# First loads of a decoder block in another order, and the first weight split on VectorE

## The chip, the cores and the metric

The kernel runs on one core of a Trainium2 chip. The core has five engines that run side by side and meet only at semaphores: TensorE (PE; its weight loads stand as PEld), VectorE (DVE), ScalarE (ACT), GpSimd (POOL) and SyncE (SP). 16 DMA engines move data between HBM and the on-chip memory. SP and ACT each issue loads to a hardware queue of their own (q1 and q10 in the trace); both queues run on the same 16 DMA engines. The metric is the device time of one launch in microseconds (us), lower is better.

## What is computed

One layer of a decoder block on 512 tokens of width 1024, in float32:

```
ada = silu(c) @ w_ada + b_ada                  # c: one vector of 1024; w_ada: 1024 x 6144
sh1, sc1, g1, sh2, sc2, g2 = split(ada, 6)
h = rms_norm(x, norm_mix_gain) * (1 + sc1) + sh1
proj = h @ w_in                                # 1024 x 7168: q, k, v, g, c_val, c_gate, gate_r, gate_c
ret  = silu(g) * head_group_norm(retention(rotary(q), rotary(k), v), ret_gn_gain)
conv = silu(layer_norm(depthwise_conv31(c_val * sigmoid(c_gate)) + b_dw)) @ w_pw2
x = x + g1 * ((sigmoid(gate_r) * ret + sigmoid(gate_c) * conv) @ w_out)
h = rms_norm(x, norm_ffn_gain) * (1 + sc2) + sh2
x = x + g2 * peer_ffn(h)                       # 8 heads pick 16 of 16384 experts for every token
out = rms_norm(x, final_norm_gain)
```

## The kernel before, in words

Every engine has its program written out by hand, and semaphores tie them together. The tokens lie in NB = 4 blocks of 128; the width of 1024 is KD = 8 pieces of 128, of which HU = 4 make a half.

**Weight units.** The projections run over chunks of 512 output columns, each in two units of 4 x 128 x 512 weights (1 MB), unit 0 first; three units fit on chip at a time (SLOTS). A unit is loaded by SP (line 381), rounded by ACT to a high part `w_hi` (line 629), and POOL takes the difference as a low part `w_lo` (line 492); PE multiplies in three products, high by high, low by high, high by low (lines 877 to 879), 48 of them in a unit. `w_low` counts the low parts that are ready, and PE waits for it at the head of each unit. A unit is loaded into its place again once PE has done with the unit three before.

**What comes ahead of unit 0.** Three strands meet there.

- adaLN: the first third of `ada` (shift and scale of the first sub-layer) is summed by DVE over eight blocks of `w_ada` of 1 MB (128 rows of 8 KB), each times its piece of silu(c) (lines 1128 and 1131; `ada_used` counts the sums). SP loads four blocks ahead and then one after each sum (line 387). PE turns the sums into columns with a vector of ones (line 941), and DVE makes `sh_col` and `sc_col` of them (lines 1147 to 1150).
- x: loaded by ACT's queue in one transfer (line 591), squared and summed by ACT block by block (line 610); DVE makes the variance of all four blocks (line 1112, in `token_variance`), ACT the root, DVE the reciprocal and the scaling of x (line 1140), PE transposes x (line 921) and ACT copies the result out (`xT`, line 637).
- columns: 31 taps of the convolution and six vectors go into the 37 rows of a tile `cols` on 37 partitions (lines 594 to 596), which PE transposes with the identity in `tab`, the tables (line 592). Two subkey tables of 64 KB go the same way (lines 597 and 598).

Then DVE modulates `xT` piece by piece (line 1160), ACT rounds it to `hT_hi` (line 642) and DVE takes the low part (line 1157); the first product needs the first of these.

**Order on the engines.** DVE: sums 0 to 2, the variance (it waits for all four squares), sum 3, the root's reciprocal, four scalings of x, sums 4 to 7, the column operations, modulation, and then 32 sums over quarter blocks of `w_ada` for the other four vectors (line 1173), angles, convolution. ACT: all its loads (lines 591 to 605, with the SiLU of c between), squares, root, copies of `cols`, subkeys and `xT`, `w_hi` of unit 0, eight `hT_hi`, `w_hi` of unit 1 and so on. SP: c, seven adaLN blocks, unit 0, the eighth block, units 1 and 2, then six quarter blocks ahead of each further unit. POOL: four memsets, then the low part of every unit in order. PE: transposes of `cols`, subkeys and x, the adaLN columns, then the units; after four chunks it uses the quarter sums (line 950).

`positions` and the gain `row` (a vector of 1024 broadcast to 128 partitions) are loaded at the end of ACT's first loads (lines 603 and 605). `positions` is used by DVE after the quarter sums; `row` by POOL after the `gate_r` chunks, and its tile is loaded anew with other gains later.

Of the kernel before, what the change touches and what calls it, by code (L numbers as in the profile page):

```python
# [22 lines left out]
ALU = mybir.AluOpType  # L23
ACT = mybir.ActivationFunctionType
F32 = mybir.dt.float32
# [5 lines left out]
P = 128  # L31
# [70 lines left out]
def block_program(nc, x, c, positions, w_ada, b_ada, norm_mix_gain, w_in, ret_gn_gain, w_dw, b_dw,  # L102
# [37 lines left out]
    with ExitStack() as ctx:  # L140
        def sem(name):
            return ctx.enter_context(nc.semaphore(name))
# [127 lines left out]

        tab_in, c_in, x_loaded, b_ada_in, pos_in = (sem(n) for n in ("tab_in", "c_in", "x_loaded", "b_ada_in", "pos_in"))
        cols_in, sub_in, row_in, x_again = (sem(n) for n in ("cols_in", "sub_in", "row_in", "x_again"))
# [38 lines left out]

        jobs = [("cols", 0), ("cols", 1), ("sub", 0)] + [("xT", i) for i in range(2 * NB)] + [("ada_cols", 0)]
        JOB_BANK = {job: n % 4 for n, job in enumerate(jobs)}
# [60 lines left out]
        def _(sp):  # L374
# [20 lines left out]
            sp.dma_start(cond, c.rearrange("a (p j) -> p (a j)", j=KD)).then_inc(c_in, 16)  # L395
            for a in range(KD - 1):
                ada_first(a)
            weight_unit(0)
            ada_first(KD - 1)
            for u in range(1, SLOTS):  # L400
                weight_unit(u)
            done = 0
            for u in range(SLOTS, UNITS):
                while done < min(ADA_QUARTERS, 6 * (u - SLOTS + 1)):
                    ada_quarter(done)
                    done += 1
                weight_unit(u)
                if u == 2 * CH["pw", 1] + 3:
                    job_is_ready(sp, "ret", RET_HEADS - 1, 1)
                    sp.dma_start(x1, x[0].rearrange("(b p) d -> p b d", p=P)).then_inc(x_again, 16)  # L410
# [73 lines left out]
        def _(pool):  # L484
# [22 lines left out]

            for u in range(UNITS):
                low_part(u)
                for n in range(2):  # L510
                    if u == 2 * CH["gate_r", n] + 4:
                        gate_product(n)
                if u == 2 * CH["gate_r", 1] + 5:
                    gain_product(range(NB // 2))
                if u == 2 * CH["gate_r", 1] + 6:
                    gain_product(range(NB // 2, NB))
# [73 lines left out]
        def _(act):  # L590
            act.dma_start(x_in, x[0].rearrange("(b p) d -> p b d", p=P)).then_inc(x_loaded, 16)
            act.dma_start(tab, tables).then_inc(tab_in, 16)
            act.wait_ge(zeroed, 1)
            act.dma_start(cols[0:TAPS, :], w_dw[0, :, 0, :]).then_inc(cols_in, 16)
            for n, v in enumerate((b_dw, conv_ln_gain, conv_ln_bias, norm_mix_gain, b_ada[:, 0:D], b_ada[:, D:2 * D])):
                act.dma_start(cols[TAPS + n:TAPS + n + 1, :], v).then_inc(cols_in, 16)
            act.dma_start(sub_raw[:, 0], peer_subkeys1[0]).then_inc(sub_in, 16)
            act.dma_start(sub_raw[:, 1], peer_subkeys2[0]).then_inc(sub_in, 16)
            act.wait_ge(c_in, 16)
            act.activation(cond, cond, ACT.Silu).then_inc(silu_c, 1)  # L600
            act.wait_ge(zeroed, 3)
            act.dma_start(ada_acc2[0:1, :], b_ada[:, 2 * D:6 * D]).then_inc(b_ada_in, 16)
            act.dma_start(pos_i, positions[0].rearrange("(b p) -> p b", p=P),
                          allow_slow_non_contiguous=True).then_inc(pos_in, 16)
            act.dma_start(row, ret_gn_gain[0].partition_broadcast(P)).then_inc(row_in, 16)
            act.wait_ge(x_loaded, 16)
            for b in range(NB):
                if b:
                    act.wait_ge(sumsq, b)
                act.activation(junk, x_in[:, b], ACT.Square, accum_out=n_s[:, b:b + 1]).then_inc(sumsq, 1)  # L610
# [262 lines left out]
        def _(pe):  # L873
# [64 lines left out]
            pe.wait_ge(ada_used, KD)  # L938
            job_may_start(pe, "ada_cols", 0)
            for m in range(2 * KD):  # L940
                mm = pe.matmul(job_bank("ada_cols", 0)[:, m:m + 1], ada_acc1[:, m * P:(m + 1) * P], ones[:, 0:1],
                               start=True, stop=True)
            mm.then_inc(job_ready, 1)

# [153 lines left out]
        def _(dve):  # L1098
# [42 lines left out]
            for j in range(4, KD):  # L1141
                ada_sum(j)
            for i in range(2):
                job_is_read(dve, "cols", i)
            job_is_ready(dve, "ada_cols", 0)
            ada_cols = job_bank("ada_cols", 0)
            st.inc(dve.tensor_tensor(sh_col, ada_cols[:, 0:KD], colsT[:, :, TAPS + 4], ALU.add))
            st.do(dve.tensor_tensor(sc_col, ada_cols[:, KD:2 * KD], colsT[:, :, TAPS + 5], ALU.add))
            dve.scalar_tensor_tensor(out=sc_col, in0=sc_col, scalar=1.0, in1=colsT[:, :, TAPS + 3],
                                     op0=ALU.add, op1=ALU.mult).then_inc(job_freed("ada_cols", 0), 1)  # L1150
            job_is_read(dve, "ada_cols", 0)
            for n in range(2 * NB):
# [5 lines left out]

            for k in range(KD):
                dve.tensor_scalar(xT[:, k], xT[:, k], sc_col[:, k:k + 1], sh_col[:, k:k + 1],  # L1160
                                  ALU.mult, ALU.add).then_inc(h_full, 1)
                if k:
                    h_low_part(k - 1)
            h_low_part(KD - 1)
# [461 lines left out]
```

## Time and profile before

| | us |
|---|---|
| median of 3 runs | 1861.66 |
| lowest, highest | 1861.14, 1868.58 |
| profiled execution, its own time | 1863.16 |
| its span, first to last instruction | 1861.3 |
| PE busy | 1736.5 (93%) |
| DVE busy | 1467.7 (79%) |
| POOL busy | 923.5 (50%) |
| ACT busy | 641.7 (34%) |
| mean granted TensorE clock | 0.973 |

The profile is of one execution. A page of it gives busy times, 40 equal slices of the span (46.5 us each) with the busy share in tenths, DMA queues and the costliest groups; the trace behind it answers for a stretch, a line or a tile. Every time in a timeline counts from the span's start. An instruction's idle time before it, with what ended it, stands in square brackets. ACTq and SPq are the sequencers of ACT and SP that issue loads: their time is that of the issue, not of the transfer.

### The profile page before, as it was taken

To read this page: it belongs to the slowest core of one execution; us is meant where nothing else is said; L and a number is where in the kernel's file an instruction comes from. 1 tells how busy PE (TensorE), PEld (TensorE's weight loads), DVE (VectorE), ACT (ScalarE), POOL (GpSimd) and SP (SyncE) were. 2 spreads that over 40 slices of the span, in tenths; PEclk is the share of its full clock that TensorE was granted. 3 is DMA by queue.
4 is the path that set the end of the run, shared out by engine and by line. 5 is a ranking of instruction groups with operands and counts; after the bars stand their busy time and mean duration, and the time that the engine had idled before them with its cause. 6 is when DMAs were issued, how large, how long until landed. Compare 5 with 4: busy or idle time off the path is not lost.

```text
span 1861.3 us, 27620 instructions
## 1 busy us (share of the span) xinstructions
PE 1736.5 (93%) x8723; PEld 1531.0 (82%) x8723; DVE 1467.7 (79%) x2464; ACT 641.7 (34%) x879; POOL 923.5 (50%) x555
## 2 busy tenths in 40 slices
PE   1899999989869999999899999999899999999995
PEld 1787888768758899998899999999788888888884
DVE  4679999547653958999979999971688888888887
ACT  3323222352232243332244444433333333333332
POOL 1343444542222267777666666675344444454441
PEclk9799999989979999999899999999999999999998
DMA  8572223211312257877678999997999999999994
GB/s 326 209 288 91 90 92 112 68 46 58 127 53 77 94 192 250 272 243 234 220 255 278 339 342 337 346 344 279 319 350 354 359 346 358 350 358 348 358 355 150
DMA packets 314624, 449.93 MB, mean 242 GB/s; under 512 B 16296, under 2 KB 229544, under 8 KB 313549
## 3 DMA queue, kind: packets, MB, share of 16 engines
q1 hardware_dynamic: 275888, 310.95, 48.8%
q0 software_dynamic: 36864, 134.23, 21.0%
q10 hardware_dynamic: 1822, 4.14, 0.6%
q8 instruction: 24, 0.39, 0.1%
q14 instruction: 26, 0.21, 0.0%
HBM read 396.83 MB, written 52.43 MB: 241 GB/s over the span
## 4 chain that ended last, share of the span: by engine, by line
PE 46%; DVE 12%; issue 2%; DMA 1%; POOL 1%; ACT 0%; DVEq 0%; SPq 0%; ACTq 0%; POOLq 0%
PE ps L877 14%; PE ps L878 14%; PE ps L879 14%; PE ps L1049 5%; DVE gathered L1443 1%; DVE onehot L1428 1%; DVE onehot L1422 1%; DMA tile_raw<-in_peer_uT 1%; DVE pairs L1431 1%; DVE idx_u L1393 1%; DVE idx_u L1388 1%; DVE work L1389 1%; DVE pos_u L1411 0%; POOL tile_lo L520 0%; DVE pos_u L1403 0%
## 5 line engine op out<-in xcount | busy, mean ns | idle before, releaser
L794 ACT ACTIVATE tile_hi<-tile_raw 128x1024 fp32r<-128x1024 f32 x256 | 271.3, 1060 | 729.5 <-PE ps L879 716.9
L520 POOL TENSOR_TENSOR tile_lo<-tile_raw,tile_hi 128x1024 fp32r<-128x1024 f32 x128 | 313.3, 2448 | 189.6 <-ACT tile_hi L794 189.3
L492 POOL TENSOR_TENSOR w_lo<-w_raw,w_hi 128x2048 fp32r<-128x2048 f32 x44 | 205.7, 4675 | 393.5 <-ACT w_hi L629 393.5
L877 PE MATMUL ps<-hT_hi,tile_hi 128*128 128x384 f32 x1024 | 351.0, 343 | 20.5 <-POOL tile_lo L520 17.9
L527 POOL DMA_INDIRECT gathered<-in_peer_v,expert_v x128 | 220.6, 1723 | 280.7 <-DVE ps L1555 244.4
L878 PE MATMUL ps<-hT_lo,tile_hi 128*128 128x384 f32 x1024 | 344.3, 336 | 0.0
L879 PE MATMUL ps<-hT_hi,tile_lo 128*128 128x384 f32 x1024 | 344.2, 336 | 0.0
L877 PE MATMUL ps<-tile_hi,wt_hi 128*128 128x512 f32 x768 | 299.6, 390 | 6.0 <-DVE wt_lo L1536 6.0
L878 PE MATMUL ps<-tile_lo,wt_hi 128*128 128x512 f32 x768 | 299.5, 390 | 0.0
L879 PE MATMUL ps<-tile_hi,wt_lo 128*128 128x512 f32 x768 | 299.4, 390 | 0.0
L877 PEld LDWEIGHTS ps<-hT_hi,tile_hi 128*128 128x128 f32 x1024 | 193.9, 189 | 28.2 <-issue 19.8
L1560 DVE TENSOR_TENSOR tile_lo<-tile_raw,tile_hi 128x1024 fp32r<-128x1024 f32 x128 | 156.9, 1226 | 68.3 <-ACT tile_hi L794 68.3
L878 PEld LDWEIGHTS ps<-hT_lo,tile_hi 128*128 128x128 f32 x1024 | 193.9, 189 | 0.0
L879 PEld LDWEIGHTS ps<-hT_hi,tile_lo 128*128 128x128 f32 x1024 | 193.7, 189 | 0.0
L1443 DVE CUSTOM_DVE_ANT_0 gathered<-gathered,ps 128x1024 f32<-128x1024 f32 x128 | 150.2, 1217 | 36.7 <-DMA gathered<-in_peer_u,expert_u 30.9
L877 PEld LDWEIGHTS ps<-tile_hi,wt_hi 128*128 128x128 f32 x768 | 144.7, 188 | 36.4 <-issue 6.3
L879 PEld LDWEIGHTS ps<-tile_hi,wt_lo 128*128 128x128 f32 x768 | 144.6, 188 | 30.1
L878 PEld LDWEIGHTS ps<-tile_lo,wt_hi 128*128 128x128 f32 x768 | 144.6, 188 | 29.9
L1555 DVE SCALAR_TENSOR_TENSOR ps<-gathered,pairs,ps 128x1024 f32<-128x1024 f32 x128 | 164.2, 1283 | 0.3
L629 ACT ACTIVATE w_hi<-w_raw 128x2048 fp32r<-128x2048 f32 x44 | 84.1, 1914 | 223.7 <-DMA w_raw<-in_w_in 158.0
L1209 DVE SCALAR_TENSOR_TENSOR ps<-glu,colsT,ps 128x512 f32<-128x512 f32 x232 | 153.1, 755 | 0.0
L877 PE MATMUL ps<-w_hi,hT_hi 128*128 128x512 f32 x384 | 150.7, 392 | 0.0
(207 smaller groups left out, 2851.3 us busy)
## 6 DMA issues: line engine op xcount, KB each, us to landing
tile_raw<-in_peer_uT SPq DMA_DIRECT2D x128, 512.0 KB, 5.2
tile_raw<-in_peer_v SPq DMA_DIRECT2D x128, 512.0 KB, 7.4
w_raw<-in_w_in SPq DMA_DIRECT2D x28, 1024.0 KB, 5.1
acts_dram<-acts SPq DMA_DIRECT2D x128, 192.0 KB, 3.8
routes_dram<-stage SPq DMA_DIRECT2D x48, 512.0 KB, 7.1
acts_in<-acts_dram SPq DMA_DIRECT2D x128, 192.0 KB, 7.0
routes_in<-routes_dram SPq DMA_DIRECT2D x64, 384.0 KB, 7.2
ada_q<-in_w_ada SPq DMA_DIRECT2D x32, 512.0 KB, 7.9
```

The lines of the kernel that those rows point to most:

```text
L492: pool.tensor_tensor(w_lo[:, u % SLOTS], w_raw[:, u % SLOTS], w_hi[:, u % SLOTS].bitcast(F32), ALU.subtract).then_inc(w_low, 1)
L520: pool.tensor_tensor(by_k(tile_lo[:, raw % 2]), tile_raw[raw], by_k(tile_hi[:, raw % 2].bitcast(F32)), ALU.subtract).then_inc(tile_low, 1)
L527: pool.indirect_dma_start(out=gathered[slot], out_offset=None, in_=table, in_offset=bass.IndirectOffsetOnAxis(ap=index, axis=0)).then_inc( ...
L794: act.activation(by_k(tile_hi[:, raw % 2]), tile_raw[raw], ACT.Copy).then_inc(tile_high, 1)
L877: pe.matmul(dst, sh, mh, start=start, stop=False)
L878: pe.matmul(dst, sh, ml, start=False, stop=False)
L879: return pe.matmul(dst, sl, mh, start=False, stop=stop)
L1049: mm = pe.matmul(ps[:, t * 2 // GT, t % (GT // 2) * P:(t % (GT // 2) + 1) * P], hot[:, slot, t, K2], hot[:, slot, t, K1], start=True, stop ...
L1209: ins = dve.scalar_tensor_tensor(out=conv[:, t] if tap == TAPS - 1 else bank, in0=glu[:, t, tap:tap + T], scalar=colsT[:, t, tap:tap + 1], ...
L1443: dve.tensor_tensor_reduce(gathered[n], gathered[n], h2_kept, 1.0, 0.0, ALU.mult, ALU.add, dots_now[:, slot:slot + 1]).then_inc(g_free[n], 1)
L1555: dve.scalar_tensor_tensor(out=yacc, in0=gathered[n], scalar=coef[:, bass.ds(four * RAW + j, 1)], in1=yacc, op0=ALU.mult, op1=ALU.add).the ...
L1560: dve.tensor_tensor(by_k(tile_lo[:, raw % 2]), tile_raw[raw], by_k(tile_hi[:, raw % 2].bitcast(F32)), ALU.subtract).then_inc(tile_low, 1)
```

## The change

- ACT's queue starts with the tables, the columns and the subkeys; x follows in four transfers of one block each, each with a semaphore of its own, and ACT's square of a block waits for that block's.
- `positions` and `row` leave ACT's queue. SP loads `positions` after units 1 and 2, and `row` after unit 14.
- SP loads unit 0 after the fourth adaLN block, then the other four blocks, and waits for seven sums ahead of units 1 and 2.
- DVE, not POOL, makes `w_lo` of unit 0, after the eighth sum; POOL starts with unit 1.
- The adaLN columns are made in two halves (a job of eight columns' worth each, shift and scale for four pieces), and DVE starts to modulate the first four pieces after the first half.

```diff
-        tab_in, c_in, x_loaded, b_ada_in, pos_in = (sem(n) for n in ("tab_in", "c_in", "x_loaded", "b_ada_in", "pos_in"))
+        tab_in, c_in, b_ada_in, pos_in = (sem(n) for n in ("tab_in", "c_in", "b_ada_in", "pos_in"))
+        x_loaded = [sem(f"x_loaded{b}") for b in range(NB)]
...
-        jobs = [...] + [("xT", i) for i in range(2 * NB)] + [("ada_cols", 0)]
+        jobs = [...] + [("xT", i) for i in range(2 * NB)] + [("ada_cols", i) for i in range(2)]
...
# SP
-            for a in range(KD - 1):
+            for a in range(KD):
                 ada_first(a)
-            weight_unit(0)
-            ada_first(KD - 1)
+                if a == KD // 2 - 1:
+                    weight_unit(0)
+            sp.wait_ge(ada_used, KD - 1)
             for u in range(1, SLOTS):
                 weight_unit(u)
+            sp.dma_start(pos_i, positions[0].rearrange("(b p) -> p b", p=P),
+                         allow_slow_non_contiguous=True).then_inc(pos_in, 16)
...
                 weight_unit(u)
+                if u == 2 * CH["v", 1]:
+                    sp.dma_start(row, ret_gn_gain[0].partition_broadcast(P)).then_inc(row_in, 16)
...
# POOL
-            for u in range(UNITS):
+            pool.wait_ge(w_low, 1)
+            for u in range(1, UNITS):
                 low_part(u)
...
# ACT
-            act.dma_start(x_in, x[0].rearrange("(b p) d -> p b d", p=P)).then_inc(x_loaded, 16)
             act.dma_start(tab, tables).then_inc(tab_in, 16)
...
             act.dma_start(sub_raw[:, 1], peer_subkeys2[0]).then_inc(sub_in, 16)
+            for b in range(NB):
+                act.dma_start(x_in[:, b], x[0, b * P:(b + 1) * P]).then_inc(x_loaded[b], 16)
             act.wait_ge(c_in, 16)
             act.activation(cond, cond, ACT.Silu).then_inc(silu_c, 1)
...
-            act.dma_start(pos_i, ...)
-            act.dma_start(row, ret_gn_gain[0].partition_broadcast(P)).then_inc(row_in, 16)
-            act.wait_ge(x_loaded, 16)
             for b in range(NB):
+                act.wait_ge(x_loaded[b], 16)
                 if b:
                     act.wait_ge(sumsq, b)
                 act.activation(junk, x_in[:, b], ACT.Square, accum_out=n_s[:, b:b + 1]).then_inc(sumsq, 1)
...
# PE
-            job_may_start(pe, "ada_cols", 0)
-            for m in range(2 * KD):
-                mm = pe.matmul(job_bank("ada_cols", 0)[:, m:m + 1], ada_acc1[:, m * P:(m + 1) * P], ones[:, 0:1], ...)
-            mm.then_inc(job_ready, 1)
+            for n in range(2):
+                job_may_start(pe, "ada_cols", n)
+                for kind in range(2):
+                    for k in range(HU):
+                        m = kind * KD + n * HU + k
+                        mm = pe.matmul(job_bank("ada_cols", n)[:, kind * HU + k:kind * HU + k + 1], ...)
+                mm.then_inc(job_ready, 1)
...
# DVE
             for j in range(4, KD):
                 ada_sum(j)
+            dve.wait_ge(w_high, 1)
+            dve.tensor_tensor(w_lo[:, 0], w_raw[:, 0], w_hi[:, 0].bitcast(F32), ALU.subtract).then_inc(w_low, 1)
...
-            for k in range(KD):
-                dve.tensor_scalar(xT[:, k], xT[:, k], sc_col[:, k:k + 1], sh_col[:, k:k + 1], ...).then_inc(h_full, 1)
-                if k:
-                    h_low_part(k - 1)
+            for n in range(2):
+                own = slice(n * HU, (n + 1) * HU)
+                job_is_ready(dve, "ada_cols", n)
+                # sh_col[:, own] and sc_col[:, own], as lines 1147 to 1150 do for all eight pieces
+                for k in range(n * HU, (n + 1) * HU):
+                    dve.tensor_scalar(xT[:, k], xT[:, k], sc_col[:, k:k + 1], sh_col[:, k:k + 1], ...).then_inc(h_full, 1)
+                    if k:
+                        h_low_part(k - 1)
             h_low_part(KD - 1)
```

## Rows read from the trace of the kernel before

**Rows 1.** The page: PE's busy share in 40 slices, in tenths.

```profile
PE   1899999989869999999899999999899999999995
```

**Rows 2.** PE's waits, whole span: line and releaser, us in total, times, longest.

```profile
PE ps L921 <- DMA cols<-in_b_ada: 33.6, 1, 33.6
...
PE ps L941 <- DVE ada_acc L1131: 10.2, 1, 10.2
```

**Rows 3.** Timeline of the first 62 us: start, duration, engine, line, operation.

```profile
0.76 0.47 ACTq L591 DMA_DIRECT2D x_in<-in_x  x1
...
3.84 0.58 ACTq L596 DMA_DIRECT2D cols<-in_b_ada  x2
...
6.06 6.54 ACTq L603 DMA_DIRECT2D pos_i<-in_positions  x1
...
12.62 13.87 ACTq L605 DMA_DIRECT2D row<-in_ret_gn_gain  x1
...
26.54 1.06 ACT L610 ACTIVATE junk<-x_in 128x1024 f32<-128x1024 f32 x1 [19.33 <-issue]
...
31.26 0.17 DVE L1112 TENSOR_SCALAR n_v<-n_s 128x4 f32<-128x4 f32 x1 [11.29 <-ACT junk L610]
...
34.73 2.74 DVE L1140 TENSOR_SCALAR x_in<-x_in,n_y 128x1024 f32<-128x1024 f32 x4
...
41.65 1.94 ACT L629 ACTIVATE w_hi<-w_raw 128x2048 fp32r<-128x2048 f32 x1
43.67 5.32 POOL L492 TENSOR_TENSOR w_lo<-w_raw,w_hi 128x2048 fp32r<-128x2048 f32 x1 [38.14 <-ACT w_hi L629]
...
51.20 6.98 PE L941 MATMUL ps<-ones,ada_acc 128*128 128x1 f32 x32 [10.24 <-DVE ada_acc L1131]
...
59.00 1.00 DVE L1160 TENSOR_SCALAR xT<-xT,sc_col,sh_col 128x512 f32<-128x512 f32 x2 [0.23 <-DVE sc_col L1149]
...
61.08 0.76 PE L877 MATMUL ps<-hT_hi,w_hi 128*128 128x512 f32 x1 [2.90 <-DVE hT_lo L1157]
```

**Rows 4.** The last four adaLN sums: ns min/median/max, first and last start.

```profile
L1131 DVE SCALAR_TENSOR_TENSOR ada_acc<-ada_w,cond,ada_acc x4: 2347/2350/6396, 37.4 to 44.7; 128x2048 f32<-128x2048 f32 x4
```

**Rows 5.** DMA queues from 18 to 26 us: packets, MB, share of 16 engines.

```profile
q1 hardware_dynamic: 426, 3.10, 94.2%
q10 hardware_dynamic: 425, 0.16, 7.5%
```

**Rows 6.** Windows: length, busy us of five engines, PE clock, DMA share, GB/s.

```profile
0.00:5.00 5.00, 0.00 (x0) 0.00 (x0) 0.00 (x0) 0.00 (x0) 4.46 (x7) 1.00 0.53 197
...
10.00:15.00 5.00, 0.00 (x0) 0.00 (x0) 2.51 (x2) 0.00 (x0) 0.00 (x0) 1.00 1.02 424
...
32.00:34.00 2.00, 0.38 (x2) 0.41 (x3) 1.97 (x3) 0.73 (x2) 0.00 (x0) 1.00 0.06 24
...
51.20:58.20 7.00, 6.98 (x32) 6.89 (x32) 0.00 (x0) 0.00 (x0) 0.00 (x0) 0.50 0.85 318
61.00:66.00 5.00, 4.92 (x12) 3.89 (x13) 5.00 (x10) 2.86 (x5) 0.00 (x0) 0.50 0.01 3
66.00:71.00 5.00, 5.00 (x23) 4.16 (x22) 4.69 (x7) 4.54 (x4) 1.76 (x1) 0.98 0.00 0
```

**Rows 7.** Timeline from 62 to 75 us.

```profile
67.26 3.71 ACT L629 ACTIVATE w_hi<-w_raw 128x2048 fp32r<-128x2048 f32 x2
...
68.00 1.29 DVE L1173 SCALAR_TENSOR_TENSOR ps<-ada_q,cond,ada_acc 128x1024 f32<-128x1024 f32 x1
...
69.24 9.19 POOL L492 TENSOR_TENSOR w_lo<-w_raw,w_hi 128x2048 fp32r<-128x2048 f32 x2 [20.24 <-ACT w_hi L629]
```

**Rows 8.** The sums' tile from 52 to 180 us: ns, first and last start.

```profile
L950 PE MATMUL ps<-ada_acc,ones x16: 590/592/687, 150.6 to 157.3; 128*128 128x512 f32 x16
...
L1173 DVE SCALAR_TENSOR_TENSOR ada_acc<-ada_q,cond,ps x4: 1279/1279/1282, 83.0 to 127.4; 128x1024 f32<-128x1024 f32 x4
```

**Rows 9.** DMA issues: engine, count, size, median us from issue to landing.

```profile
cond<-in_c SPq DMA_DIRECT2D x1, 4.0 KB, 1.7
```

More of the change, by code:

```diff
@@ L309, in block_program @@
         out_ready, out_written = sem("out_ready"), sem("out_written")
-        jobs = [("cols", 0), ("cols", 1), ("sub", 0)] + [("xT", i) for i in range(2 * NB)] + [("ada_cols", 0)]
+        jobs = [("cols", 0), ("cols", 1), ("sub", 0)] + [("xT", i) for i in range(2 * NB)] + [("ada_cols", i) for i in range(2)]
         JOB_BANK = {job: n % 4 for n, job in enumerate(jobs)}
@@ L602, in _ @@
             act.dma_start(ada_acc2[0:1, :], b_ada[:, 2 * D:6 * D]).then_inc(b_ada_in, 16)
-            act.dma_start(pos_i, positions[0].rearrange("(b p) -> p b", p=P),
-                          allow_slow_non_contiguous=True).then_inc(pos_in, 16)
-            act.dma_start(row, ret_gn_gain[0].partition_broadcast(P)).then_inc(row_in, 16)
-            act.wait_ge(x_loaded, 16)
             for b in range(NB):
+                act.wait_ge(x_loaded[b], 16)
                 if b:
@@ L938, in _ @@
             pe.wait_ge(ada_used, KD)
-            job_may_start(pe, "ada_cols", 0)
-            for m in range(2 * KD):
-                mm = pe.matmul(job_bank("ada_cols", 0)[:, m:m + 1], ada_acc1[:, m * P:(m + 1) * P], ones[:, 0:1],
-                               start=True, stop=True)
-            mm.then_inc(job_ready, 1)
+            for n in range(2):
[3 more added lines that the diff above has]
+                        m = kind * KD + n * HU + k
+                        mm = pe.matmul(job_bank("ada_cols", n)[:, kind * HU + k:kind * HU + k + 1],
+                                       ada_acc1[:, m * P:(m + 1) * P], ones[:, 0:1], start=True, stop=True)
+                mm.then_inc(job_ready, 1)
             for kind, n in chunks[:CH["q", 0]]:
@@ L1142, in _ @@
                 ada_sum(j)
+            dve.wait_ge(w_high, 1)
+            dve.tensor_tensor(w_lo[:, 0], w_raw[:, 0], w_hi[:, 0].bitcast(F32), ALU.subtract).then_inc(w_low, 1)
             for i in range(2):
                 job_is_read(dve, "cols", i)
[L1145 to L1151, printed above, removed]
             for n in range(2 * NB):
@@ L1157, in h_low_part @@
                 dve.tensor_tensor(hT_lo[:, k], xT[:, k], hT_hi[:, k].bitcast(F32), ALU.subtract).then_inc(h_low, 1)
-            for k in range(KD):
-                dve.tensor_scalar(xT[:, k], xT[:, k], sc_col[:, k:k + 1], sh_col[:, k:k + 1],
-                                  ALU.mult, ALU.add).then_inc(h_full, 1)
-                if k:
-                    h_low_part(k - 1)
+            for n in range(2):
+                own = slice(n * HU, (n + 1) * HU)
+                job_is_ready(dve, "ada_cols", n)
+                bank = job_bank("ada_cols", n)
+                st.inc(dve.tensor_tensor(sh_col[:, own], bank[:, 0:HU], colsT[:, own, TAPS + 4], ALU.add))
+                st.do(dve.tensor_tensor(sc_col[:, own], bank[:, HU:2 * HU], colsT[:, own, TAPS + 5], ALU.add))
+                dve.scalar_tensor_tensor(out=sc_col[:, own], in0=sc_col[:, own], scalar=1.0, in1=colsT[:, own, TAPS + 3],
+                                         op0=ALU.add, op1=ALU.mult).then_inc(job_freed("ada_cols", n), 1)
+                job_is_read(dve, "ada_cols", n)
+                for k in range(n * HU, (n + 1) * HU):
+                    dve.tensor_scalar(xT[:, k], xT[:, k], sc_col[:, k:k + 1], sh_col[:, k:k + 1],
+                                      ALU.mult, ALU.add).then_inc(h_full, 1)
+                    if k:
+                        h_low_part(k - 1)
             h_low_part(KD - 1)
```

## The prediction

> **What bounds the kernel now.** I read the busy slices first. In the profile of before, PE is busy at nine tenths in nearly every one of the 40 slices but the first, which holds one tenth [rows 1]. The list of PE's waits says the same of this stretch: PE stands 33.6 us for the last of the `cols` loads, and later 10.2 us for the last adaLN sum on DVE [rows 2]. So from the first product of the first weight unit on, PE sets the pace, and what the change does to the time is how much earlier or later that first unit runs. All edits lie before it, or are loads for later.
>
> The timeline of the first 62 us shows what the first product (61.08) waits for [rows 3]. ACT's queue holds two loads whose issue takes long, `pos_i` (6.54 us) and `row` (12.62 to 26.49), and ACT does nothing until 26.54; then it squares four blocks of x at 1.06 us plus a short read, so that DVE's variance comes at 31.26. DVE's program has that variance ahead of the fourth adaLN sum, so five of eight sums lie behind it: one sum, the root, four scalings of x (from 34.73), and four sums (from 37.4), the last of which starts at 44.7 and takes 6.40 us where the others take 2.35 [rows 3, 4]. POOL's split of the first weight unit runs from 43.67 to 48.99, beside that long sum. PE turns the sums into columns from 51.20 for 6.98 us, DVE has its scale and shift at 59.00 and PE starts 2.08 us after that.
>
> **What x waits for after the change.** x no longer leads ACT's queue but comes behind the tables, the columns and the subkeys; `row` and `pos_i` are gone from it. What counts is the landing of x's fourth block, since the variance needs all four. The rows show what sits ahead of it. From 18 to 26 us the two queues moved 426 and 425 packets: a row of one, then a row of the other, whatever their sizes [rows 5]. From 32 to 34 us the DMA share is 0.06, one engine of sixteen, at 24 GB/s [rows 6], and the wait for `cols` ends there, 33.6 [rows 2], though these loads were issued in the first 5 us. I read this as follows: the 31 taps and 6 single vectors, rows of 4 KB, all pass through one engine. The count agrees. On that engine x had 32 rows of 4 KB (131 KB), the tables 8 rows of 5.4 KB (43 KB), `cols` 37 rows (152 KB), and beside them SP sent seven adaLN blocks, 56 rows of 8 KB (459 KB): 785 KB. An engine moves 424/16 = 26.5 GB/s [rows 6], so this takes 29.6 us; the flow starts at 5 - 5 x 197/424 = 2.7 us [rows 6]. That gives 32.3, 1.3 us short of the 33.6 seen. Spread over all engines, x, tables and columns (2.9 MB) at half of the 424 GB/s would have been there 14 us after 2.7.
>
> The same account for after: tables 43, `cols` 152, subkeys 8, x 131, together 334 KB in 93 rows. Row for row, SP sends in that time four adaLN blocks (262 KB), the weight unit now placed behind them (65 KB in 32 rows), and of the blocks 4 to 6, asked for as soon as the sums 0 to 2 are done, between 15 and 24 rows (123 to 197 KB), depending on how many rows ACT's queue moves alone at the start. The sum is 784 to 858 KB, 29.6 to 32.4 us; with 2.7 and the 1.3 that the account lacked, x is complete at 33.6 to 36.4. I take the middle, 35.0. One square with its read is (31.26 - 26.54)/4 = 1.2 us, the others being done by then. **The variance comes at 36.2, 4.9 us later than now.** ACT is free in time, but its freedom is not used.
>
> **The other terms, step by step.**
> - POOL no longer splits the first unit, so the last adaLN sum takes 2.35 and not 6.40: -4.05, since nothing else of DVE's or ACT's changes beside it. (Were its length its own, this term would be 0 and the sum 1865.1.) The sums end at 51.15 + 4.9 - 4.05 = 52.0. Blocks 4 to 6 have landed by then; block 7 is asked for after the fourth sum, near 39, and needed at 49.6.
> - The split on DVE has no row of this shape. The bounds are DVE's own 128x2048 operation, 2.35 us, and POOL's 5.32 [rows 3, 4]. I take 2.35, the same engine and size. It lies in the 3.5 us in which PE makes the first half of the columns (6.98/2), so it costs nothing; at 5.32 it would delay the first half by 1.8. It waits for `w_hi` of that unit, now at 41.65; that moves by 4.9, to end at 48.5, ahead of 52.0.
> - Two halves of columns: DVE starts modulating at 52.05 + 3.5 + 0.8 = 56.4, and its first high and low part are ready 2.08 later, at 58.4, before PE is done with the second half, 52.05 + 6.98 = 59.0. So PE goes straight on. The gap of now, 58.2 to 61.08, goes: -2.9. The later half adds three small operations, 0.7 us, to DVE's run, which only the second weight unit sees.
> - PE's clock: it is granted at half, 1.2 GHz, while PE makes the columns and in the first 5 us of unit 0 (12 products from 61 to 66, against 23 in the next 5 us at full) [rows 6]. Twelve products at 0.42 instead of 0.22 cost 2.4 us. The level was full again near 66.2, 15.0 us after PE resumed at 51.20. I let it come as long after 52.05, at 67.0: 8.0 us of unit 0 at half, 19 products, 3.8 us: +1.4. (With the rise where it is now, 17 products, +1.0.)
> - Second unit: POOL's low part ends at 69.24 + 9.19/2 = 73.8, 14.8 after modulation starts [rows 3, 7]; after the change 56.4 + 14.8 + 0.7 = 71.9. PE needs it at 59.0 + 48 x 0.225 + 3.8 = 73.6. Covered by 1.7; beyond that a faster clock gives nothing.
> - SP: units 1 and 2 are asked for at seven sums, about 49.6, and ACT comes to unit 1 after all parts of h, at 67.26 now [rows 7], near 65 then; hidden. `pos_i` on SP stands before the adaLN quarters: at its 6.54 us they are asked for at 57 instead of 52, and DVE turns to them near 66 (68.00 now [rows 7]). Even 13.87 us more (the issue of `row`) would only eat slack: the quarter sums end near 128.7 and PE uses them at 150.6 [rows 8]. `row` behind unit 14 is read much later. Zero.
> - ACT: four issues of x (0.47 each [rows 3]) stand before the SiLU of c, and delay it by about 2 us. DVE's first three sums take 6 us and have to end only by 36, so even issues blocked like `row` would be hidden.
>
> **The sum.** +4.9 - 4.05 - 2.9 + 1.4 = -0.65 us. The profiled execution took 1863.16 (span 1861.3 and 1.9 around it): 1862.5. Against the median of the three runs, 1861.66, that is 1861.0. Its own range: x at 33.6 to 36.4 (1.4 either way), the clock from 1.7 better (the cover above) to 5.8 worse (all 48 products at half cost 9.6): 1857.9 to 1868.2, most of it below 1866.
>
> A rule that speaks against cutting x in four is in the Trainium skill, page "DMA: Bandwidth & Descriptors", section "Rules for kernel authors": bring small transfers together into large ones; section "Anatomy of one DMA" of that page puts the fixed part of each at about 2.0 us. By it, as an estimate, three more transfers in a row would cost 6 us and the sum would be 1867. The trace has no such gap between queued loads: the DMA share stays at 1.02 from 10 to 15 us [rows 6] while loads of several tensors follow each other.
>
> **The rivals.**
> - *The columns do not hold x up* (the 0.06 share is a straggler of another kind, and each engine gets its 58 rows of ACT's queue alike): tables, subkeys and x, 190 KB an engine, beside 58 rows of SP (32 of 8 KB, 26 of 2 KB, 315 KB), 19.1 us from 2.7, x complete near 22.3, the variance at 23.5, 7.7 us earlier. Then -7.7 - 4.05 - 2.9 + 1.4 = -13.25: 1848.4. For it: `row` and `pos_i` visibly block ACT until 26.5. Against it: 33.6 for `cols` fits one engine to about a microsecond.
> - *Slower, by the clock of unit 0.* PE's early transposes now come in two bursts far apart (columns near 20, x from 40), so it may be granted half for longer. Without the clock the change gains 2.05; now 2.4 is lost, so up to 4.45 may be lost, 22 products: if the rise comes later than 59.0 + 22 x 0.42 = 68.3, the kernel is slower. With the whole unit at half it is 9.6 - 2.4 - 2.05 = +5.15: 1866.8. For it: the level now stays at half through all columns and 12 products. Against it: PE has no gap left between the columns and unit 0.
> - *Each block of x pays for a transfer of its own.* A load of 4 KB alone took 1.7 us from issue to landing [rows 9]; if the blocks went one after the other with that between them, x would be complete at 35.0 + 3 x 1.7 = 40.1: 1866.1. Little speaks for it while SP's rows fill the engines.
>
> **How the numbers follow.** Forecast (within 3 us of 1861.0) 0.65; slower by the clock 0.18; early x 0.09; transfers of their own 0.03; something that I do not see 0.05. About 0.5%, 9.3 us, is what a measurement of this kernel can tell from no change. Only the early x reaches that: faster 0.12 with part of the unseen. Slower by as much needs the clock and a late x together: 0.05. The rest, 0.83, is no change. To hold 8 in 10 the range takes in the clock's case and the way to early x: 1853 to 1867.
>
> **What would show it.** The wait of ACT for x's fourth block should end at 34 to 36 and DVE's variance stand near 36 (early x: before 25); `cols` should be there near 20; the last adaLN sum should take 2.35; no gap should lie between PE's columns and its first product, near 59; the granted clock should be full near 67. A first product before 52 or after 63 makes the prediction wrong.

## The result, and the profile after

The changed kernel takes 1852.33 us (median of 9 runs, 1850.07 to 1859.26); the kernel before took 1863.18 beside it (9 runs, 1860.81 to 1868.58). The ratio is 0.9945, 95% interval 0.993 to 0.9961: 10.9 us or 0.6% faster, where I had forecast 0.65 us and a time between 1853 and 1867. The profiled execution took 1851.94 us with a span of 1850.1, 11.2 under the one of before; all shifts below come from these two.

| busy us (share of the span) | before | after |
|---|---|---|
| PE | 1736.5 (93%) | 1734.4 (94%) |
| DVE | 1467.7 (79%) | 1464.4 (79%) |
| POOL | 923.5 (50%) | 917.4 (50%) |
| ACT | 641.7 (34%) | 641.5 (35%) |
| mean granted TensorE clock | 0.973 | 0.978 |

The page's slices of PE answer to [rows 1]. One has changed: the ninth (370 to 416 us) held eight tenths and holds nine:

```profile
PE   1899999999869999999899999999899999999995
```

PE's waits over the whole span answer to [rows 2]; the wait for `cols` ends at 21.7, the one for the sums is 4 us shorter, and one for the scaled x has come:

```profile
PE ps L926 <- DMA cols<-in_b_ada: 21.7, 1, 21.7
PE ps L926 <- DVE x_in L1148: 17.2, 1, 17.2
...
PE ps L949 <- DVE ada_acc L1139: 6.2, 1, 6.2
```

The timeline of the first 62 us after the change answers to [rows 3] and [rows 4]:

```profile
5.05 6.98 ACTq L606 DMA_DIRECT2D x_in<-in_x  x4
...
13.61 1.29 DVE L1136 TENSOR_SCALAR ada_acc<-ada_w,cond 128x2048 f32<-128x2048 f32 x1 [13.61 <-ACT cond L608]
...
26.48 1.06 ACT L615 ACTIVATE junk<-x_in 128x1024 f32<-128x1024 f32 x1 [12.91 <-DMA x_in<-in_x]
...
35.75 1.06 ACT L615 ACTIVATE junk<-x_in 128x1024 f32<-128x1024 f32 x1 [0.72 <-DMA x_in<-in_x]
...
36.93 0.17 DVE L1120 TENSOR_SCALAR n_v<-n_s 128x4 f32<-128x4 f32 x1 [17.11 <-ACT junk L615]
...
43.06 9.71 DVE L1139 SCALAR_TENSOR_TENSOR ada_acc<-ada_w,cond,ada_acc 128x2048 f32<-128x2048 f32 x4
...
52.69 2.28 DVE L1152 TENSOR_TENSOR w_lo<-w_raw,w_hi 128x2048 fp32r<-128x2048 f32 x1
...
52.82 6.99 PE L949 MATMUL ps<-ones,ada_acc 128*128 128x1 f32 x32 [6.20 <-DVE ada_acc L1139]
56.53 0.16 DVE L1166 TENSOR_TENSOR sh_col<-ps,colsT 128x4 f32<-128x4 f32 x1 [1.56 <-PE ps L949]
...
59.67 0.77 PE L882 MATMUL ps<-hT_hi,w_hi 128*128 128x512 f32 x1
```

The fourth block of x comes at 35.75, the variance at 36.93, the last four sums run in 9.71 us (2.35 each and no 6.40), the split of unit 0 takes 2.28 us beside PE's columns, and the first product follows at 59.67 with no idle time ahead of it. All this is within 0.8 us of the steps that I had put down. The windows of unit 0 answer to [rows 6]:

```profile
61.00:66.00 5.00, 5.00 (x15) 3.87 (x15) 4.83 (x13) 2.82 (x6) 0.00 (x0) 0.58 1.00 407
66.00:71.00 5.00, 5.00 (x24) 4.14 (x23) 4.33 (x4) 3.43 (x2) 3.22 (x1) 1.00 0.04 16
```

The level rises from half to full near 65.2. I matched PE's 8723 products one to one in the two traces. From product 120 to product 1440 (382 us) each starts 1.2 us earlier than before, as the startup makes them. At 396 us (product 1500) they start 9.4 us earlier, at 410 us 10.7, at 639 us 10.0 and at the end 11.3. So 9.5 us of the gain arise in one stretch of 30 us that the change does not touch.

**What happens there.** DVE ends the layer norm of the convolution with eight multiplications (tile `conv` by `cv_y`), while ACT rounds the high part of a weight unit and hands the unit to POOL for its low part. That unit is the first of `w_pw` (unit 28). The timeline of before:

```profile
371.25 11.52 DVE L1254 TENSOR_TENSOR conv<-conv,cv_y 128x512 f32<-128x512 f32 x8
...
372.38 1.92 ACT L629 ACTIVATE w_hi<-w_raw 128x2048 fp32r<-128x2048 f32 x1 [4.13 <-DMA w_raw<-in_w_pw]
...
374.38 5.03 POOL L492 TENSOR_TENSOR w_lo<-w_raw,w_hi 128x2048 fp32r<-128x2048 f32 x1 [4.17 <-ACT w_hi L629]
...
382.80 5.76 ACT L697 ACTIVATE conv<-conv,colsT 128x512 f32<-128x512 f32 x8 [7.20 <-DVE conv L1254]
```

and the same of after:

```profile
370.06 4.91 DVE L1266 TENSOR_TENSOR conv<-conv,cv_y 128x512 f32<-128x512 f32 x8
...
372.04 1.92 ACT L634 ACTIVATE w_hi<-w_raw 128x2048 fp32r<-128x2048 f32 x1 [4.97 <-DMA w_raw<-in_w_pw]
...
374.04 5.41 POOL L498 TENSOR_TENSOR w_lo<-w_raw,w_hi 128x2048 fp32r<-128x2048 f32 x1 [5.02 <-ACT w_hi L634]
...
375.27 5.76 ACT L702 ACTIVATE conv<-conv,colsT 128x512 f32<-128x512 f32 x8
```

POOL starts 3.13 us after DVE's first multiplication before the change, and 3.98 us after it now. The timeline of before from 374.5 us on shows the last three multiplications alone:

```profile
374.27 8.50 DVE L1254 TENSOR_TENSOR conv<-conv,cv_y 128x512 f32<-128x512 f32 x3
```

The sixth began at 374.27, as five had begun 0.60 apart; the other two stand behind POOL. The timelines at 376.0 and at 380.7 us, still before the change, show what each stands behind:

```profile
374.38 5.03 POOL L492 TENSOR_TENSOR w_lo<-w_raw,w_hi 128x2048 fp32r<-128x2048 f32 x1 [4.17 <-ACT w_hi L629]
374.87 5.09 DVE L1254 TENSOR_TENSOR conv<-conv,cv_y 128x512 f32<-128x512 f32 x1
...
379.38 2.84 POOL L506 TENSOR_TENSOR ret_gate<-ret_gate,row 128x1024 f32<-128x1024 f32 x1
379.89 2.88 DVE L1254 TENSOR_TENSOR conv<-conv,cv_y 128x512 f32<-128x512 f32 x1
```

The seventh took 5.09 us beside POOL's low part and the eighth 2.88 beside POOL's next operation, where the others took 0.68 to 0.69 each, so that the eight took 11.52 us. Now all eight are through in 4.91 and POOL takes 0.4 longer. ACT waits for the multiplications (its SiLU starts 7.53 us earlier now), and its copies of q and k come behind that. PE's waits from 150 to 425 us, of before and then of after, show the end of the chain. Before:

```profile
PE ps L921 <- ACT qT L719: 7.5, 1, 7.5
PE ps L979 <- ACT kT L719: 0.9, 1, 0.9
```

After:

```profile
PE ps L987 <- ACT kT L724: 1.4, 1, 1.4
PE ps L926 <- ACT qT L724: 1.1, 1, 1.1
```

And PE's clock fell with that wait. The window of 18 us that holds it, before (columns as in [rows 6]):

```profile
393.00:411.00 18.00, 11.58 (x38) 8.39 (x39) 5.38 (x22) 10.91 (x15) 9.02 (x2) 0.62 0.05 18
```

and after:

```profile
393.00:411.00 18.00, 16.56 (x72) 12.83 (x71) 4.29 (x21) 3.10 (x4) 4.56 (x1) 1.00 0.00 1
```

Before, the granted clock averages 0.62; after, it stays at 1.00. The wait for q is 6.4 us shorter (7.5 less 1.1) and the one for k 0.5 longer (1.4, not 0.9); the rest of the 9.5, between 3 and 4 us, is what the products at half the clock cost.

**Why POOL comes later.** ACT rounds the high part as soon as the load has landed, that is, when all sixteen DMA engines have reported their part of it. The page's queue q14 carries instruction fetches: transfers of 8 KB that belong to no load of the kernel. The DMA page of 370 to 372.6 us (40 slices of 65 ns, busy share in tenths; below it packets, MB and share of one queue), before:

```profile
DMA  9998999999999898999899999999411000004000
...
q14 instruction: 1, 0.01, 1.0%
```

and after:

```profile
DMA  9989999999763320000000000000000000000000
...
q14 instruction: 2, 0.02, 1.5%
```

Before, the data end at slice 31 (372.0), ACT starts 0.4 us later, and an instruction fetch of 8 KB (the lone 4, at 372.4) comes when all has landed. After, the data end at slice 15 (371.0) and ACT starts 1.1 us later: two fetches, at 370.57 and 370.63, fell among the load's last packets, and one of the sixteen DMA engines reported its part at 372.01, the next to last at 371.36. That is a fetch against a landing, 0.65 us, and it was still to be shown that it decides 9 us.

### The profile page after: what moved, and what is told of

Its sections match the earlier page's. It is cut to its first block, busy times and chain, and to the rows that moved or that the text cites. A ratio compares the mean times of both kernels' runs of the same rounds, so it can differ in the third digit from the quotient of the medians.

```text
span 1850.1 us, 27630 instructions
## 1 busy us (share of the span) xinstructions
PE 1734.4 (94%) x8723; PEld 1530.6 (83%) x8723; DVE 1464.4 (79%) x2468; ACT 641.5 (35%) x879; POOL 917.4 (50%) x554
## 4 chain that ended last, share of the span: by engine, by line
PE 46%; DVE 12%; issue 2%; DMA 1%; POOL 1%; ACT 0%; DVEq 0%; SPq 0%; ACTq 0%; POOLq 0%
PE ps L882 14%; PE ps L884 14%; PE ps L883 14%; PE ps L1057 5%; DVE gathered L1455 1%; DVE onehot L1440 1%; DVE onehot L1434 1%; DMA tile_raw<-in_peer_uT 1%; DVE pairs L1443 1%; DVE idx_u L1405 1%; DVE idx_u L1400 1%; DVE work L1401 1%; DVE pos_u L1423 0%; POOL tile_lo L527 0%; DVE pos_u L1415 0%
## 5 line engine op out<-in xcount | busy, mean ns | idle before, releaser
L498 POOL TENSOR_TENSOR w_lo<-w_raw,w_hi 128x2048 fp32r<-128x2048 f32 x43 | 200.4, 4662 | 387.9 <-ACT w_hi L634 387.9
L1572 DVE TENSOR_TENSOR tile_lo<-tile_raw,tile_hi 128x1024 fp32r<-128x1024 f32 x128 | 156.9, 1226 | 68.4 <-ACT tile_hi L799 68.3
L882 PEld LDWEIGHTS ps<-tile_hi,wt_hi 128*128 128x128 f32 x768 | 144.7, 188 | 36.4 <-issue 6.3
```

The lines of the kernel that those rows point to most:

```text
L498: pool.tensor_tensor(w_lo[:, u % SLOTS], w_raw[:, u % SLOTS], w_hi[:, u % SLOTS].bitcast(F32), ALU.subtract).then_inc(w_low, 1)
L882: pe.matmul(dst, sh, mh, start=start, stop=False)
L1572: dve.tensor_tensor(by_k(tile_lo[:, raw % 2]), tile_raw[raw], by_k(tile_hi[:, raw % 2].bitcast(F32)), ALU.subtract).then_inc(tile_low, 1)
```

## The experiments

**Theory A:** the gain arises at 371 us, where DVE either does its eight multiplications ahead of POOL's low part or loses 6.6 us to it and to POOL's next operation. I call this the race. **Rival B:** the multiplications only show it, and what pays is the earlier first unit or the new order of loads. **Theory C**, later: what decides A is an instruction fetch among the last packets of unit 28's load.

### POOL held back at 371 us, on both kernels

```diff
             for u in range(...):
+                if u == 2 * CH["pw", 0]:
+                    pool.wait_ge(y_ready, KD)
                 low_part(u)
```

On the kernel before:

> The kernel before, with one wait more: POOL starts the low part of the first pointwise unit only after DVE's eight multiplications by the reciprocal root. Theory A (what the two traces part at: POOL's low part starts 3.1 us into these multiplications, takes the turn and holds the last two back for 6.6 us, which sends ACT, PE and the clock late): the multiplications take 4.9 us instead of 11.5, PE's wait at the q and k transposes falls from 7.5 to under 2 us, and the kernel comes at 1853 to 1856, 8 us below before. Rival B (the gain lies in the first 62 us, and the later shift only follows it): the stall goes but another wait takes its place, and the time stays within 2 us of before.

On the changed kernel:

> The changed kernel with the same wait on POOL. Theory A: in the profiled execution of the changed kernel POOL came too late to take the turn, so the wait changes nothing there: 1850 to 1853, and the executions that were 5 to 8 us longer go. It is faster than e1 by the gain of the first 62 us alone, 1 to 2 us. Rival B: e1 and e2 differ by the whole 10 us.

Before with the wait: 1856.19 us (5 runs), ratio 0.9954, interval 0.9941 to 0.9967. After with the wait: 1852.22 (5 runs), 0.9942, 0.9929 to 0.9955, as without it; these five lie between 1851.30 and 1853.35, while two of the nine without the wait took 1857.72 and 1859.26. That the race was lost in those two is likely, not shown. The timeline of before with the wait:

```profile
371.87 4.91 DVE L1256 TENSOR_TENSOR conv<-conv,cv_y 128x512 f32<-128x512 f32 x8
...
376.86 4.63 POOL L492 TENSOR_TENSOR w_lo<-w_raw,w_hi 128x2048 fp32r<-128x2048 f32 x1 [6.03 <-DVE conv L1256]
```

POOL's operation takes 4.63 us by itself, the multiplications 4.91, and PE waits 0.9 for the copy of q. The products are 0.6 us late up to 383 us and 9.2 early at 410: theory A, with not one load moved. Rival B falls for this part. Only 5.65 us are left at the end of that profile, since the products lose 4.4 us again between 735 and 964 us, in the experts' stage. PE's waits for POOL from 640 to 1000 us sum to 17.4 us there, 13.6 in the changed kernel and 14.7 before. What makes that stage differ from execution to execution stays open; 3.7 us are lost there in the run with sixteen empty instructions below, and 4.6 in the one with the taps in two loads. This is at least part of why the two kernels with the wait lie 4.0 us apart, where I had expected 1 to 2.

### The race put back, and taken away, by timing alone

Two needless operations (0.89 us together) ahead of the eight multiplications in the changed kernel:

```diff
+            for _ in range(2):
+                st.do(dve.tensor_scalar(cv_t, cv_t, 1.0, None, ALU.mult))
             for t in range(KD):
                 dve.tensor_tensor(conv[:, t], conv[:, t], cv_y, ALU.mult).then_inc(y_ready, 1)
```

> The changed kernel with two further DVE operations on one 128x512 tile ahead of the eight multiplications, 1.4 us in all. Theory A: POOL's low part now starts with two or three multiplications to go, takes the turn, and the kernel loses 6 to 9 us: 1859 to 1862, that is, the time of before. Rival B: at most the 1.4 us are lost: 1852 to 1854.

Four empty instructions at the head of DVE's program, in the kernel before:

```diff
+            for _ in range(4):
+                dve.engine_nop()
             dve.wait_ge(silu_c, 1)
```

> The kernel before with four empty instructions at the head of DVE's program, where DVE waits for 7 us anyway. Theory C (why the race came out another way: the change adds DVE instructions, and so an instruction fetch of 8 KB moves to an earlier point of DVE's program, from just behind the landing of the first pointwise unit into it, and that landing comes 0.6 us late): the fetch moves into the load, the load lands 0.3 to 0.7 us later, and POOL loses the race wholly or in part: 1852 to 1860. Rival D (the fetch has nothing to do with it): the time of before within 1.5 us.

The first gave 1860.08 us (11 runs, 1853.1 to 1866.06; ratio 0.9977, 0.9963 to 0.999): most of the gain is gone. The profiled execution shows the race lost, and PE then waits 8.4 us for the copy of q:

```profile
371.38 11.52 DVE L1268 TENSOR_TENSOR conv<-conv,cv_y 128x512 f32<-128x512 f32 x8
...
374.42 5.13 POOL L498 TENSOR_TENSOR w_lo<-w_raw,w_hi 128x2048 fp32r<-128x2048 f32 x1 [5.00 <-ACT w_hi L634]
```

Its shortest runs, near 1853, have no profile; that the race went the other way in them is likely, not shown. The second gave 1853.71 us (6 runs; ratio 0.9954, 0.9942 to 0.9967): the kernel before, with its old order of loads, gains 9.9 us (1863.64 beside it, 17 runs) from four instructions that do nothing. Its timeline:

```profile
371.50 4.91 DVE L1256 TENSOR_TENSOR conv<-conv,cv_y 128x512 f32<-128x512 f32 x8
...
373.71 1.92 ACT L629 ACTIVATE w_hi<-w_raw 128x2048 fp32r<-128x2048 f32 x1 [5.21 <-DMA w_raw<-in_w_pw]
...
375.71 5.18 POOL L492 TENSOR_TENSOR w_lo<-w_raw,w_hi 128x2048 fp32r<-128x2048 f32 x1 [5.25 <-ACT w_hi L629]
```

### Controls: another engine, and more instructions

The kernel before with four empty instructions on POOL (`pool.engine_nop()` ahead of its unit loop), with sixteen on DVE instead of four, and the changed kernel with four on DVE:

> The kernel before with four empty instructions at the head of POOL instead of DVE. Theory C (the four instructions on DVE moved one of DVE's instruction fetches into the last microsecond of the load of unit 28, whose landing then came 0.65 to 0.85 us late on one engine): nothing is moved on DVE, the low part of unit 28 starts about 2.3 us behind the landing's square of time as before and beside the eight multiplications, these take 11.52 us, PE stands about 7.5 us at the q and k transposes, and the time is that of the kernel before, about 1863. Rival (any small shift of any engine decides the start at 371 us anew, and the kernel before is the unlucky case): the multiplications take 4.91, and the time is about 1853 to 1856.

> The kernel before with sixteen empty instructions at the head of DVE instead of four. Theory C: sixteen move the fetch by twelve instructions more, so that it comes ahead of the load of unit 28 and not in its last microsecond; the load lands when it did, the multiplications take 11.52 us again and the time is about 1863. Rival (more instructions on DVE ahead of the stage are what helps, wherever the fetch falls): the multiplications take 4.91 us and the time is about 1853.

> The changed kernel with four empty instructions at the head of DVE. Theory C: the fetch that now falls at 370.8, in the load's last microsecond, comes four instructions earlier; if that is still inside the load's last microsecond the time stays at about 1852, if not the multiplications take 11.52 us and the time is about 1862; I hold the second for a little likelier (0.55). Rival (the change itself, by what it does to the first unit, gives the gain): four instructions of some 0.25 us together move nothing, and the time is 1852.

They took 1863.51 (10 runs; 1.0002, 0.9988 to 1.0016), 1864.41 (10 runs; 0.9996, 0.9983 to 1.0009) and 1852.29 us (4 runs; 0.9932, 0.9908 to 0.9956). The table takes from each trace the fetches near the load's end, its last two landings of sixteen, and what follows, in us:

| kernel | fetch | last two landings | POOL's start after the first multiplication | the eight | median |
|---|---|---|---|---|---|
| before | 372.39 | 372.35, 372.36 | 3.13 | 11.52 | 1863.2 |
| before, 4 on POOL | 372.24 | 372.22, 372.23 | 3.15 | 11.51 | 1863.5 |
| before, 16 on DVE | none | 372.14, 372.17 | 3.13 | 11.52 | 1864.4 |
| after, two operations | 370.84, 371.07 | 372.36, 372.39 | 3.04 | 11.52 | 1860.1 |
| before, 4 on DVE | 372.26 | 372.84, 373.69 | 4.21 | 4.91 | 1853.7 |
| after | 370.57, 370.63 | 371.36, 372.01 | 3.98 | 4.91 | 1852.3 |
| after, 4 on DVE | 370.44 | 371.04, 371.59 | 3.70 | 4.91 | 1852.3 |

In the kernel before, the fetch at 372.39 is DVE's: four instructions on POOL leave it behind the landing, four on DVE bring it into the load, and sixteen take it away to 340.5. So more instructions are no help by themselves, and any disturbance is none either: the rivals of these controls fall. Where a fetch comes 1.1 to 1.6 us ahead of the load's last landing, that landing is 0.55 to 0.85 us behind the next to last (in the kernel with the two operations, two engines are 0.64 behind the other fourteen). The five runs with POOL held back fit: the four on the changed kernel, three of them further below, have such fetches 1.0 to 1.6 us ahead and one or two landings 0.45 to 0.80 behind the rest; the one on the kernel before has its fetch 0.08 ahead and no landing more than 0.1 behind. How a fetch delays a landing, no run shows.

The run of the changed kernel with four on DVE held a surprise. Of its two fetches (370.57 and 370.63; my expectation had one, at 370.8), DVE's went to 357.1, out of the load, and the other stayed. By theory C as I had put it, the time should then have been about 1862; the other fetch alone still delayed the landing, and it was 1852.29. That fetch is not one that the four instructions on DVE move, so I take it for another engine's; which one is open, and in the kernel before none stood there beside DVE's.

### The startup's own terms

On the changed kernel with POOL held back, so that the race is out of it (1852.22): first the low part of unit 0 back on POOL, then DVE waiting for both halves of the columns before it starts.

```diff
-            pool.wait_ge(w_low, 1)
-            for u in range(1, UNITS):
+            for u in range(UNITS):
...
-            dve.wait_ge(w_high, 1)
-            dve.tensor_tensor(w_lo[:, 0], w_raw[:, 0], w_hi[:, 0].bitcast(F32), ALU.subtract).then_inc(w_low, 1)
```

> e2 with POOL making the low part of unit 0 again, as before the change. If the 6.4 us of the last adaLN sum came from POOL's split beside it, that sum is long again: 5 to 6.5 us instead of 2.35, the first product 3 to 4 us later than in e2, and the time 1854.5 to 1857. If its length had another cause, the first product stays where it is in e2.

```diff
-                job_is_ready(dve, "ada_cols", n)
+                job_is_ready(dve, "ada_cols", 1)
```

> e2 with DVE waiting for both halves of the columns before it starts on the first. The account of the prediction: modulation starts 3.5 us later and the first product 2.9 us later than in e2, 62.6, with a gap on PE of that length: 1854 to 1856. If the halves buy nothing, the first product stays at 59.7.

Medians 1856.27 (10 runs; ratio 0.9971, 0.9959 to 0.9983) and 1855.08 (6 runs; 0.9961, 0.9949 to 0.9974). The timelines, first of the low part on POOL:

```profile
43.18 13.76 DVE L1140 SCALAR_TENSOR_TENSOR ada_acc<-ada_w,cond,ada_acc 128x2048 f32<-128x2048 f32 x4
...
49.90 4.89 POOL L498 TENSOR_TENSOR w_lo<-w_raw,w_hi 128x2048 fp32r<-128x2048 f32 x1 [44.37 <-ACT w_hi L635]
...
63.84 0.77 PE L883 MATMUL ps<-hT_hi,w_hi 128*128 128x512 f32 x1
```

then of the columns in one piece:

```profile
62.58 0.77 PE L884 MATMUL ps<-hT_hi,w_hi 128*128 128x512 f32 x1 [2.68 <-DVE hT_lo L1162]
```

With POOL beside them the four sums take 13.76 instead of 9.71 us, 4.05 more, and the first product comes at 63.84 instead of 59.73. With one piece it comes 2.85 later, behind an idle 2.68. Both terms of my sum stand at the first product, -4.05 and -2.9, and the medians lie as far apart (4.05 and 2.86).

### The columns over sixteen engines

Last, the largest term, x behind `cols`. If the 31 taps pass through one DMA engine because 31 rows don't divide, a load of 16 rows and one of 15 should not:

```diff
-            act.dma_start(cols[0:TAPS, :], w_dw[0, :, 0, :]).then_inc(cols_in, 16)
+            for rows in (slice(0, 16), slice(16, TAPS)):
+                act.dma_start(cols[rows, :], w_dw[0, rows, 0, :]).then_inc(cols_in, 16)
...
-            pe.wait_ge(cols_in, 16 * 7)
+            pe.wait_ge(cols_in, 16 * 8)
```

> The changed kernel with POOL's wait of e2, and the 31 taps loaded in two transfers of 16 and 15 rows in place of one of 31. If the 31 rows pass through one engine and x behind them (the account of the prediction), two such transfers spread over 16 and 15 engines, and the busiest engine has 29 rows less ahead of x: tables 43 KB, 8 KB of taps, six single rows 25, subkeys 8, x 131, with 64 rows of SP's queue beside them (262 and 65 KB), 542 KB, 20.5 us after 2.7 and 1.3 more: x complete near 24.5, the variance near 26 instead of 37, the first product near 49 instead of 59.7, and the kernel 8 to 12 us faster than e2: 1840 to 1844. If the rival holds (something else delays x), nothing changes by more than 2 us.

1847.23 us (5 runs, 1843.53 to 1848.98; ratio 0.9909, 0.9895 to 0.9922), the fastest of all, 15.6 us under the kernel before (1862.82 beside it), but not the 1840 to 1844 that I had expected. PE's waits (the first `cols`) in it:

```profile
PE ps L929 <- DMA cols<-in_b_ada: 11.9, 1, 11.9
```

and the timeline of its start:

```profile
5.68 2.11 ACTq L609 DMA_DIRECT2D x_in<-in_x  x4
...
25.41 1.06 ACT L618 ACTIVATE junk<-x_in 128x1024 f32<-128x1024 f32 x1 [1.86 <-DMA x_in<-in_x]
...
26.59 0.17 DVE L1123 TENSOR_SCALAR n_v<-n_s 128x4 f32<-128x4 f32 x1 [10.52 <-ACT junk L618]
...
49.33 0.77 PE L885 MATMUL ps<-hT_hi,w_hi 128*128 128x512 f32 x1
```

`cols` is there at 11.9 and not 21.7, x's fourth block at 25.41 and not 35.75, the issue of x takes 2.11 us and not 6.98, and the first product comes at 49.33 and not 59.67. The 0.06 of the DMA share in [rows 6] was one engine, as I had read it. The Trainium skill, page "DMA: Bandwidth & Descriptors", section "Why a DMA increments its semaphore by 16 and not by 1", has the reason: a load from SP or ACT uses as many of the 16 engines as divide its slowest dimension, which for 31 rows is one. This trace agrees, by the 10.3 us. My forecast was right for the start and missed what follows: against the changed kernel with POOL held back, 7.4 of the 10.3 us are left at 383 us, since PE waits 2.5 us near 320 for DVE's convolution, and 3.2 at the end of the profile (5.0 between the medians); what goes after 383 goes in the experts' stage.

## Why the prediction failed

**The step that failed** is the first: "from the first product of the first weight unit on, PE sets the pace, and what the change does to the time is how much earlier or later that first unit runs." PE's first slice and two of its waits told of the start, and I took all that follows as a constant that shifts along. The fifth entry of the same list of waits, 7.5 us for the copy of q, and the 8 in the ninth slice of [rows 1] marked a place where that is not so: there PE does not set the pace, and its length hangs on two engines that start within a microsecond of each other. A shift of everything by 1.2 us would have left it alone. A shift of one landing against DVE by 0.85 us did not. What the runs showed in its place: 9.5 of the 11.2 us between the profiles arise there, the kernel before gets 7.4 to 9.9 us from a wait or from four empty instructions with no load moved, and the start gives 1.2. That the change fell on the lucky side of this race is chance, not something that it was made for. I had given "something that I do not see" 0.05; the range ended 0.7 us above the measured time. My own sign of being wrong, a first product before 52 or after 63, looked at the start alone and did not show (59.67).

The steps of the sum, in the profiled executions:

- x: 35.0 forecast for the fourth block, 35.75 seen; the variance came 5.67 later, not 4.9. Within the bounds that I had set (33.6 to 36.4).
- POOL off the sums: -4.05 forecast; PE's columns start 1.62 later, which is 5.67 - 4.05. Confirmed by the experiment.
- The split on DVE: 2.35 taken, with 5.32 as the upper bound; it took 2.28, and DVE still waited 1.56 us for the first half of the columns behind it. Hidden.
- Halves: -2.9 forecast, -3.03 seen.
- The second unit: its low part was to be ready in time, and PE has no wait between 60 and 130 us.
- The clock: +1.4 forecast, about +0.2 seen. The first product came 1.41 earlier and product 120 comes 1.22 earlier. I had let the rise come as long after PE's resumption as before, 15.0 us; it came 12.4 after it (65.2 less 52.8). This term was sized too large, by 1.2.
- ACT: I had priced x's four issues at 0.47 each; they took 6.98 us together, and the SiLU of c slipped to 13.36. The cover that I named held: DVE idles 17.11 us ahead of the variance. `pos_i` on SP took 0.51 us, under the 6.54 that I had allowed.

Together -1.21 us (5.67 - 4.05 - 3.03 + 0.2), against -0.65 forecast and -1.19 to -1.22 seen up to 383 us. That the two are so near is partly luck: x cost 0.77 more than forecast and the clock 1.2 less.

The rivals did not come: x was not early (variance at 36.9, not under 25), the level rose at 65.2 and not past 68.3, and x's blocks did not wait for one another to 40. In the sum of the first I had slipped: 19.1 us from 2.7 is 21.8 and not 22.3, which makes that rival 1847.9. For the estimate of 1867, the section "Anatomy of one DMA" of the Trainium skill's page "DMA: Bandwidth & Descriptors" gives its 2.0 us for loads that GpSimd issues, and these four came from ACT; the variance at 36.93 leaves no room for 6 us more.

What came was a mechanism that I had used in the startup (POOL's low part against DVE's 128x2048 sums, 6.40 against 2.35) and not looked for again. The Trainium skill, page "SBUF — State Buffer", section "SBUF: two separate sides", describes it: a VectorE operation with two inputs in SBUF and a GpSimd operation that reads SBUF share a pair of ports as a lock; whichever starts first has it for the whole instruction, and the other blocks. This trace agrees in the 11.52 us, where the seventh multiplication stands behind the whole of POOL's low part and the eighth behind its next operation. Who counts as first is less plain: DVE's eighth still went ahead when POOL came during the seventh (3.70 us after the first), and its seventh did not when POOL came during the sixth (3.13). What decides between them is open.

## What to carry over

A kernel whose main engine is busy at nine tenths has still a few places where another engine sets the pace; look up each wait in the list, and ask of each whether two engines meet in it by chance. A gain of half a per cent that came with an edit is not yet the edit's: matching the products of the two traces one by one shows where it arises, and a hold at that place or a few empty instructions show whether the edit is needed for it. Where a race like this is found, close it with a wait (1856.2 us here with the old order of loads, 1852.2 with the new), and split small loads so that their rows divide over the DMA engines.

## What the runs showed of the hardware that I had not expected

- Four empty instructions on one engine were worth 9.9 us of 1863.6, by moving a fetch of 8 KB into the tail of a load; sixteen were worth nothing.
- In the eight runs with a fetch 1.0 to 1.6 us ahead of the load's last landing, one or two engines reported 0.45 to 0.85 us behind the rest; in the other four none was more than 0.1 behind.
- POOL's low part of 5.0 us, with the operation behind it, cost the eight multiplications 6.6 us (11.52 against 4.91) when it came 3.0 to 3.15 us after their start, and nothing when it came 3.70 or more after it.
- A load of 31 rows of 4 KB held up by 10 us what stood behind it in its queue; as 16 and 15 rows it did not.
